# Loading w_down's first eight tiles ahead of w_up's ninth, with GpSimd's first subtraction after the second norm

### Which function is being tuned?

```python
def conformer_conv_module(h, w_in, b_in, dw, dw_b, ln_g, ln_b, w_out, b_out):
    u = h @ w_in + b_in
    a, g = jnp.split(u, 2, axis=-1)
    u = a * jax.nn.sigmoid(g)
    u = causal_dwconv(u, dw, dw_b)                     # 31 taps
    u = jax.nn.silu(layernorm(u, ln_g, ln_b))
    return u @ w_out + b_out

def conv_ffn(h, w_up, dw, dw_b, w_down):
    u = causal_dwconv(h @ w_up, dw, dw_b)              # 3 taps
    g, v = jnp.split(u, 2, axis=-1)
    return (jax.nn.silu(g) * v) @ w_down

x = x + conformer_conv_module(rmsnorm(x, norm_mix), ...)
x = x + conv_ffn(rmsnorm(x, norm_ffn), ...)            # w_up 1024 x 5632, w_down 2816 x 1024
```

### Which lines change?

SyncE's loop over w_down and the later w_up tiles is cut in two. The first eight w_down tiles are issued one after the other, each when the output projection has finished with its slot. Then the ninth and later w_up tiles alternate with the ninth and later w_down tiles, the w_up tile first. GpSimd waits for all eight tiles of `hT` before its first subtraction.

```diff
-            for p in range(NP):
-                if p < SMALL:
-                    sp.wait_ge(out_done, p + 1)
-                else:
-                    sp.wait_ge(wd_lo_ready, p - SMALL + 1)
+            for p in range(SMALL):
+                sp.wait_ge(out_done, p + 1)
                 load_small(KT + p, w_down[p])
+            for p in range(NP - SMALL):
                 if p + BIG < NP:
                     sp.wait_ge(up_v, p + 1)
                     load_big(KT + BIG + p, w_up[p + BIG])
+                sp.wait_ge(wd_lo_ready, p + 1)
+                load_small(KT + SMALL + p, w_down[p + SMALL])
@@
+            pool.wait_ge(h2_ready, KT)
             for p in range(NP):
                 pool.wait_ge(wd_hi_ready, p + 1)
                 g.tensor_tensor(wd_lo[:, p % WD, :], ...)
```

### Where does the old version spend its time?

How to read it: one execution, slowest core, us unless ns; L and a number is a source line. 1 busy time by engine, 2 the same in 40 slices (tenths; PEclk the granted TensorE clock), 3 DMA queues, 4 the chain that set the end, 5 groups by cost and what they waited for, 6 DMA issues and landing times.

```text
span 194.3 us, 3909 instructions; the slowest of 8 cores (192.6 to 194.3 us)
## 1 busy us (share of the span) xinstructions
PE 185.9 (96%) x1380; PEld 176.1 (91%) x1380; DVE 118.2 (61%) x347; ACT 109.0 (56%) x273; POOL 95.0 (49%) x120
## 2 busy tenths in 40 slices
PE   5969999999999999999899999999999999999993
PEld 4859999999997999999889999999999999999981
DVE  1469999999997634591454445454444546466641
ACT  3514988899697953332454445444444445655541
POOL 3920898999881000310444444444444545566540
PEclk9999999999999999999999999999999999999999
DMA  6999999999999932049999999999999999200002
GB/s 123 267 343 323 337 334 343 352 320 339 341 342 336 341 114 82 0 143 306 320 301 330 304 324 297 337 314 320 320 301 335 308 322 353 79 0 0 3 0 108
DMA packets 9811, 48.87 MB, mean 251 GB/s; under 512 B 1216, under 2 KB 1344, under 8 KB 6080
## 3 DMA queue, kind: packets, MB, share of 16 engines
q1 hardware_dynamic: 9504, 48.31, 76.6%
q10 hardware_dynamic: 288, 0.31, 0.5%
HBM read 48.09 MB, written 0.52 MB: 250 GB/s over the span
## 4 chain that ended last, share of the span: by engine, by line
PE 84%; DMA 8%; DVE 4%; ACT 1%; SPq 1%; issue 0%; DVEq 0%
PE ps L724 35%; PE ps L634 17%; PE ps L736 15%; PE ps L678 7%; DMA small<-in_w_down 5%; DMA xT<-in_x 3%; PE ps L668 3%; PE ps L601 3%; DVE sq L429 2%; PE ps L605 1%; PE ps L658 1%; PE ps L656 1%; DVE sq L433 1%; ACT wd_hi L395 1%; PE ps L616 0%
## 5 line engine op out<-in xcount | busy, mean ns | idle before, releaser
L291 POOL TENSOR_TENSOR wd_lo<-small,wd_hi 128x1024 fp32r<-128x1024 f32 x22 | 52.0, 2365 | 76.7 <-ACT wd_hi L395 76.7
L724 PEld LDWEIGHTS ps<-hT,big 128*128 128x128 f32 x672 | 78.2, 191 | 2.0 <-issue 0.5
L724 PE MATMUL ps<-hT,big 128*128 128x130 f32 x672 | 78.5, 275 | 0.3 <-DVE hT L564 0.3
L342 ACT ACTIVATE prods<-uT,cols 128x130 f32<-128x130 f32 x94 | 29.5, 390 | 5.2 <-DVE uT L458 5.2
L395 ACT ACTIVATE wd_hi<-small 128x1024 fp32r<-128x1024 f32 x22 | 23.2, 1055 | 16.1 <-DMA small<-in_w_down 16.0
L634 PE MATMUL ps<-hT,big 128*128 128x160 f32 x224 | 32.1, 299 | 0.0
L577 DVE SCALAR_TENSOR_TENSOR y_g<-ps,cols,y_g 128x128 f32<-128x128 f32 x21 | 7.4, 351 | 38.8 <-ACT y_g L407 38.8
L634 PEld LDWEIGHTS ps<-hT,big 128*128 128x128 f32 x224 | 30.9, 190 | 0.0
L508 DVE SCALAR_TENSOR_TENSOR ps<-uT,cols,ps 128x130 f32<-128x130 f32 x110 | 30.2, 345 | 0.0
L274 POOL TENSOR_TENSOR pool_acc<-pool_acc,prods 128x130 f32<-128x130 f32 x62 | 24.9, 436 | 0.1
L414 ACT ACTIVATE act_hi<-act 128x128 fp32r<-128x128 f32 x22 | 6.8, 310 | 24.6 <-DVE act L586 24.6
(11 more groups left out here) (97 smaller groups left out, 204.7 us busy)
## 6 DMA issues: line engine op xcount, KB each, us to landing
big<-in_w_up SPq DMA_DIRECT2D x22, 1024.0 KB, 8.0
small<-in_w_down SPq DMA_DIRECT2D x22, 512.0 KB, 9.5
big<-in_w_in SPq DMA_DIRECT2D x7, 1024.0 KB, 17.4
small<-in_w_out SPq DMA_DIRECT2D x8, 512.0 KB, 25.8
xT<-in_x SPq DMA_DIRECT2D x2, 320.0 KB, 5.3
big<-in_w_in SPq DMA_DIRECT2D x2, 256.0 KB, 7.3
big<-in_w_in SPq DMA_DIRECT2D x1, 512.0 KB, 9.6
out<-out_sb SPq DMA_DIRECT2D x1, 256.0 KB, 2.4
```

The lines of the kernel that those rows point to most:

```text
L291: g.tensor_tensor(wd_lo[:, p % WD, :], small[:, p % SMALL, :], wd_hi[:, p % WD, :].bitcast(F32), ALU.subtract).then_inc(wd_lo_ready, 1)
L342: s.activation(prods[:, number % RING, :], uT[:, c, j:j + TC], ACT.Copy, scale=tap_col(c, j)).then_inc(product_ready, 1)
L724: ins = mm(ps[:, (2 * p + half) % UP_BANKS, 0:TC], big[:, p % BIG, half, k, :], h2, start=(k == 0), stop=(k == KT - 1))
```

### How fast was the old version?

| | before |
|---|---|
| time, median of 3 runs | 196.74 us (196.52 to 197.45) |
| time of the profiled execution | 196.6 us |
| span of its slowest core (core 1) | 194.3 us |
| spans of cores 0 to 7 | 193.6, 194.3, 193.9, 194.2, 193.2, 192.6, 194.1, 194.0 us |
| granted TensorE clock, mean of each core | 0.995 to 1.000 |
| TensorE matmul busy | 185.9 us (96%) |
| VectorE, ScalarE, GpSimd busy | 61%, 56%, 49% |
| moved by DMA | 48.87 MB, mean 251 GB/s |

### What happened to the run time?

Faster: a run takes 1.0% less time than it did.

The kernel took 194.41 us (median of 6 runs, 194.12 to 194.63) where the kernel before took 196.53 us (6 runs, 195.94 to 197.45): a ratio of 0.9897, 95% interval 0.9874 to 0.9921. That is 2.1 us less; 0.6 us was forecast. The profiled execution took 194.15 us, and its slowest core, core 5, has a span of 192.1 us where the slowest before had 194.3.

A forecast was written before the change was run, and what follows sets the result against it. TensorE was taken to bound the kernel from the second norm on. Core 1 would gain 1.0 plus 0.3 us, but cores 3 and 7 limit the slowest core's gain to 0.7 us: 196.1 us, range 195.3 to 196.9.

The forecast's parts named there:

- the late w_down tile: Down products: w_down's second tile, issued behind w_up's ninth, delays core 1's second activation by 1.0 us; earlier issue removes that wait.
- GpSimd's subtraction stretched a VectorE multiply at the norm: Second norm: a 128x2 VectorE multiply took 2.35 us beside a GpSimd subtract; holding GpSimd until hT is written shortens it.
- the cost of that collision: Wait for hT at the second norm: 0.3 us of TensorE's time, which holding GpSimd back would win.
- the waits of the other cores: Cores 3 and 7, second activation: only 0.4 and 0.2 us lost, plus 0.3 us each at hT.
- the slowest core moves by 0.7 us: Kernel end: cores 3 and 7 end near 193.5 us, so the slowest core goes from 194.3 to about 193.6 us.
- nothing was given back: Later w_up tiles: queued behind 4 MB but needed some 30 us later, so they cost nothing.
- the norm and the tile: Core 1: 0.3 us at hT and 1.0 us at the second activation, summed to 1.3 us.

### Why was the prediction right in its mechanism and wrong in its size?

**The main cause.** Two delays that overlap in time held TensorE between the second norm and the first down products, and the change removed both. TensorE's order there is up pair 0, up pairs 1 and 2, the first down product, up pair 3, the second down product. The first and the last of these on the slowest core before (core 1), and then on the slowest core after (core 5):

```profile
79.84 3.74 PE L724 MATMUL ps<-xg,big 128*128 128x130 f32 x32
...
97.43 0.47 PE L736 MATMUL ps<-wd_hi,act_hi 128*128 128x512 f32 x1 [0.97 <-ACT act_hi L414]
```
```profile
79.73 3.74 PE L725 MATMUL ps<-xg,big 128*128 128x130 f32 x32
...
95.31 0.48 PE L737 MATMUL ps<-wd_hi,act_hi 128*128 128x512 f32 x1
```

From start to start that is 17.59 us before and 15.58 us after: 2.01 us, which with 0.11 us of an earlier start is the whole difference between the ends of TensorE's work, 190.93 and 188.82 us. The load order is the larger part: the new load order alone, with GpSimd not held back, gives 195.24 us, and holding GpSimd back on top of it makes 194.41. Holding GpSimd back with the old load order gives nothing measurable, 196.38 us, ratio 0.9995 (0.9971 to 1.002).

**Right: the late w_down tile.** The prediction said that w_down's second tile was issued behind w_up's ninth, landed late, and delayed the second activation. On the slowest core before it was issued 4.14 us after up pair 0 began; its split (ScalarE's rounding of the tile to `wd_hi`) began 9.33 us later, and from the split to the down product it took 4.12 us: 17.59 us in all, 2.01 more than TensorE needs. Issuing each w_down tile just one place earlier, with GpSimd held back and the idle DMA stretch left nearly as it was, gave 194.19 us and no wait. So it is one place in the issue order that counted, not eight tiles or 4 MB.

**Right: GpSimd's subtraction stretched a VectorE multiply at the norm.** It took 2.35 us beside the subtraction and 0.16 us without it.

**Wrong: the cost of that collision, taken as 0.3 us.** That was the wait for `hT`, the normed input that VectorE writes tile by tile, as the profile lists it for TensorE. The cost was 0.8 us on every core: 0.48 us before the first matmul on hT, and 0.30 us inside up pairs 1 and 2. The load order with GpSimd not held back took 0.8 us more than the full change. The wait in the profile covers the first of these parts only, and even that short. The second part fits the writes of hT, which before ran beside up pair 1 (83.39 to 85.60 us on core 1, TensorE reading from 83.89) and after the change end as it begins (81.09 to 83.30 us on core 5, TensorE reading from 83.30); that this is its cause was not tested by itself.

**Wrong: the waits of the other cores, taken as 0.4 and 0.2 us.** The prediction took these from the profile's waits of cores 3 and 7, added 0.3 us each at hT, and so let the slowest core move by 0.7 us only. Without a wait, an up pair and its down product take 4.95 us. Cores 3 and 7 lost 0.9 and 0.6 us against this rhythm, and core 6, which was not read, 1.4 us. So the step "the slowest core moves by 0.7 us" failed, and it carried the number and the range: the slowest core moved by 2.2 us, from a span of 194.3 to 192.1. The reason can be read off TensorE's timeline of core 7. After the change, up pair 3 starts at 91.70 us, with a shown length of 3.73 us, and the next down product starts at 95.19, which is 0.24 us before the shown end. Before, it came at 96.50 us, 0.18 us after the shown end of 92.59 + 3.73, and the profile names 0.2 us; but the step grew from 3.49 to 3.91 us, by 0.42. The waits compared in this way are shown 0.2 to 0.3 us too short: those listed as 1.0, 0.7 and 0.5 us on cores 1, 0 and 2 were intervals 1.22, 1.00 and 0.73 us too long. A shorter one does not appear: core 5 has no such wait listed and lost 0.4 us.

Read by starts, the trace before gives nearly the measured result. On core 1 the two losses are 0.8 + 1.2 = 2.0 us, the 0.8 with the unhindered steps of the trace after. Taking 0.8 us and each core's own excess from the ends of TensorE's work leaves core 1 still the latest at 188.9 us, 2.0 us earlier, so about 194.7 us against the 194.4 measured.

**Right: nothing was given back.** The prediction held that the w_up tiles, queued behind the 4 MB of eight w_down tiles, would still come in time. They caused no wait, and the down products kept the interval of 4.95 us on all cores up to the last up pair.

**Not seen: that the two parts do not add.** The prediction summed the norm and the tile as independent terms. That did no harm to this forecast, as the change removes both; but winning 0.8 us at the norm with the old load order only made the waits at the down products grow from a mean of 0.86 to 1.53 us. The second tile's issue is dated from the end of up pair 0, which the norm does not move. The third tile's is dated from up pair 1 and did move, by 0.8 us, yet on core 3 its split began no earlier. What set its landing was not tested; from 88 to 138 us the DMA engines of that core were busy for 95% or more of every 5 us in both kernels, so a longer time in the queue is the likely reason.

### What carries over to other kernels?

On an engine that should never stop, measure a stall as the step from start to start against the same step where nothing is waited for, not by the wait that a profile lists; look at every core that is near the slowest. When an engine is late for two reasons in a row, ask whether the second moves when the first is removed: what is won at the first is lost again if the second hangs on something else. A load needs a lead of its landing time plus the work between landing and use, here 9.3 + 4.1 us on the slowest core, and one more place in the issue order can be all that is missing.

### What did the runs show of the hardware?

A VectorE instruction with two SBUF inputs that came while a GpSimd subtraction read two tiles in SBUF was held until about the end of the subtraction, which takes some 2.4 us. The traces show it for three forms: 2.35 us instead of 0.16 for a 128x2 tensor-tensor multiply, 2449 ns instead of 343 for a 128x130 write of hT (with GpSimd held back only until that multiply was done), and 1.82 us for a 128x128 step of the convolution, `y_g`, which took 0.35 on core 1 before. With one input in PSUM the same VectorE line was not held. The timeline of core 5 after the change shows both, each after the subtraction that was running when it began:

```profile
84.06 1.82 DVE L578 SCALAR_TENSOR_TENSOR y_g<-first_tile,cols,y_g 128x128 f32<-128x128 f32 x1 [0.27 <-ACT y_g L408]
...
92.57 2.36 POOL L292 TENSOR_TENSOR wd_lo<-small,wd_hi 128x1024 fp32r<-128x1024 f32 x1 [1.52 <-ACT wd_hi L396]
...
92.87 0.35 DVE L578 SCALAR_TENSOR_TENSOR y_g<-ps,cols,y_g 128x128 f32<-128x128 f32 x1 [1.00 <-ACT y_g L408]
```

The first reads `first_tile` in SBUF and ends at 85.88 us, just after the subtraction that began at 83.38 and took 2.36; the second reads PSUM and takes 0.35 us while a subtraction runs. The Trainium skill, on the page "SBUF — State Buffer", section "Who interferes with whom", says that a VectorE instruction with two SBUF inputs contends with a GpSimd instruction that reads SBUF; its section "SBUF: two separate sides" adds that whichever of the two starts first gets the shared pair of ports for the whole instruction. The traces agree, with 2.35 us and 2449 ns. So the change moved this collision rather than ended it: it now falls on the 1.82 us of `y_g`, where the first activation has time, as no down product waits.
